# Page numbers of the second four samples' keys read into registers ahead, and two samples' keys moved from GpSimd's loads to SyncE's

**Trace summary.** How to read it: one execution, slowest core, us unless ns; L and a number is a source line. 1 busy time by engine, 2 the same in 40 slices (tenths; PEclk the granted TensorE clock), 3 DMA queues, 4 the chain that set the end, 5 groups by cost and what they waited for, 6 DMA issues and landing times.

```text
span 1181.5 us, 22958 instructions
## 1 busy us (share of the span) xinstructions
PE 1139.1 (96%) x8076; PEld 1081.8 (92%) x8076; DVE 897.6 (76%) x1599; ACT 604.6 (51%) x1159; POOL 614.6 (52%) x515
## 2 busy tenths in 40 slices
PE   7999999989999999999999999999799999998998
PEld 5699989977899999999999999999689899997998
DVE  6577456754686699999958878886489788886886
ACT  5445364532353454554556777765345455554552
POOL 2422134441000287877687777113658788888630
PEclk9999899999999999999999999999889999999999
DMA  7773439777665367777776666679579999998993
GB/s 247 272 229 92 135 97 325 243 225 259 197 239 176 99 181 176 167 170 188 175 184 140 168 152 170 177 238 344 196 259 350 313 329 312 317 316 272 337 340 120
DMA packets 129683, 263.64 MB, mean 223 GB/s; under 512 B 34656, under 2 KB 69024, under 8 KB 128992
## 3 DMA queue, kind: packets, MB, share of 16 engines
q1 hardware_dynamic: 90000, 208.08, 53.1%
q0 software_dynamic: 36848, 50.69, 17.2%
q10 hardware_dynamic: 2720, 3.40, 0.8%
HBM read 246.18 MB, written 20.09 MB: 225 GB/s over the span
## 4 chain that ended last, share of the span: by engine, by line
PE 84%; DVE 5%; issue 4%; ACT 2%; another core or an unknown queue 2%; POOLq 1%; DMA 1%; POOL 0%; ACTq 0%; DVEq 0%
PE ps L2311 27%; PE ps L2386 16%; PE ps L2316 14%; PE ps L2393 9%; PE ps L1857 2%; PE ps L2021 2%; PE ps L1877 2%; PE ps L2124 1%; PE ps L1943 1%; PE ps L2360 1%; PE ps L2112 1%; PE ps L1884 1%; PE ps L2129 1%; PE ps L2341 1%
## 5 line engine op out<-in xcount | busy, mean ns | idle before, releaser
L1060 ACT ACTIVATE w_hi<-ring 128x1024 fp32r<-128x1024 f32 x280 | 296.9, 1060 | 354.6 <-issue 174.6
L1557 DVE TENSOR_TENSOR w_lo<-ring,w_hi 128x1024 fp32r<-128x1024 f32 x271 | 330.4, 1221 | 122.3 <-ACT w_hi L1060 78.2
L2311 PE MATMUL ps<-h_hi,w_hi 128*128 128x288 f32 x1088 | 294.9, 299 | 0.5 <-ACT w_hi L1060 0.5
L2311 PE MATMUL ps<-h_lo,w_hi 128*128 128x288 f32 x1024 | 277.3, 295 | 0.0
L676 POOL DMA_INDIRECT gates<-arena x128 | 240.6, 1879 | 69.7 <-issue 48.1
L2311 PEld LDWEIGHTS ps<-h_hi,w_hi 128*128 128x128 f32 x1088 | 205.5, 189 | 1.2 <-ACT w_hi L1060 1.0
L2311 PEld LDWEIGHTS ps<-h_lo,w_hi 128*128 128x128 f32 x1024 | 192.5, 188 | 0.0
L2316 PE MATMUL ps<-h_hi,w_lo 128*128 128x288 f32 x1088 | 168.0, 297 | 2.2 <-DVE w_lo L1557 2.2
L687 POOL DMA_INDIRECT arena<-in_v,aux x88 | 120.2, 1366 | 86.4 <-PE ps L2360 49.1
L2386 PE MATMUL ps<-h_hi,w_hi 128*128 128x448 f32 x672 | 154.0, 372 | 6.3 <-issue 5.5
L2316 PEld LDWEIGHTS ps<-h_hi,w_lo 128*128 128x128 f32 x1088 | 152.2, 189 | 2.7 <-DVE w_lo L1557 2.7
(11 more groups left out here) (379 smaller groups left out, 1998.8 us busy)
## 6 DMA issues: line engine op xcount, KB each, us to landing
ring<-in_uT SPq DMA_DIRECT2D x128, 512.0 KB
ring<-in_v SPq DMA_DIRECT2D x128, 512.0 KB
ring<-in_wout SPq DMA_DIRECT2D x32, 512.0 KB
ring<-in_wT SPq DMA_DIRECT2D x28, 512.0 KB
gates<-aux SPq DMA_DIRECT2D x32, 256.0 KB, 6.2
ring<-in_wtok SPq DMA_DIRECT2D x8, 512.0 KB
act_kept<-arena SPq DMA_DIRECT2D x32, 128.0 KB
aux<-gates SPq DMA_DIRECT2D x16, 256.0 KB
```

The costliest lines, as they stand in the source:

```text
L1060: act.activation(w_hi[e % 2][:, :], ring[:, (W_O + e) % RING, :], ACT.Copy).then_inc(S["w_high"], 1)
L1557: dve.tensor_tensor(w_lo[e % 2][:, :], ring[:, (W_O + e) % RING, :], w_hi[e % 2][:, :].bitcast(F32), ALU.subtract)\
L2311: last = pe.matmul(ps[:, bank, 0:NT], w_hi[e % 2][:, k * P:(k + 1) * P], mov[:, k, :], start=(k == 0 and mov is mov_hi), stop=False, skip_ ...
```

**Timings so far.**

- three runs: 1177.38, 1196.87, 1206.50 us (median 1196.87)
- profiled execution: 1183.23 us, span 1181.5 us, mean granted TensorE clock 0.985
- TensorE busy: 1139.1 us (96%)
- VectorE, ScalarE, GpSimd busy: 897.6, 604.6, 614.6 us
- chain that ended last: PE 84%, DVE 5%, issue 4%, ACT 2%, DMA 1%
- key pages of all samples: 32 issued by SyncE, 32 by GpSimd, 64 KB each

**Task.**

```python
def gather_pages(pool, page_table):
    g = pool[page_table]                       # 8 pages of 128 positions for each sample
    return g.reshape((g.shape[0], g.shape[1] * g.shape[2]) + pool.shape[2:])

# in block(), for the samples:
past = {'ks': gather_pages(cache_slc_k[layer], page_table), ...,
        'kw': cache_win_k[layer], ...}
s_s = jnp.einsum('bqgrd,bqgkld->bqgrkl', q_r, k_g) * scale      # selected branch
o_win = window_cached(qr, kw, vw, past['kw'], past['vw'], start) # window branch
```

**Change tried.** The four pages of the pieces h = 0 of samples 6 and 7 are issued by SyncE instead of GpSimd. SyncE reads the page numbers of these two pieces and of the four pieces h = 1 of samples 4 to 7 (24 in all) in one run, two slots of the ring earlier than it issues the first of these transfers. Its order of issue is then h = 1, h = 0 of samples 6 and 7, and the windows. The two moved pieces count on the semaphore `k_in{b}_1`, so that the product with them waits until all pieces of the sample are there.

```diff
+BY_SP = (6, 7)
...
+        def page_of(eng, at):
+
+            return eng.value_load(ptab[0:1, at:at + 1], min_val=0, max_val=NPOOL - 1)
+
-        def load_keys(eng, b, h):
+        def load_keys(eng, b, h, pages=None):
...
             for p in range(4):
-                at = b * PAGES + 4 * h + p
-                page = eng.value_load(ptab[0:1, at:at + 1], min_val=0, max_val=NPOOL - 1)
+                page = pages[b, h][p] if pages else page_of(eng, b * PAGES + 4 * h + p)
                 eng.dma_start(kplaces[b % 4][h][:, p * P:(p + 1) * P], A["cache_slc_k"][bass.ds(page, 1)].rearrange("o p c -> (o p) c"))\
-                    .then_inc(S[f"k_in{b % 4}_{h}"], 16)
+                    .then_inc(S[f"k_in{b % 4}_{1 if b in BY_SP else h}"], 16)
...
+                if i == w_mg(14) - 2:
+                    known = {(b, h): [page_of(sp, b * PAGES + 4 * h + p) for p in range(4)]
+                             for h, b in [(0, b) for b in BY_SP] + [(1, b) for b in range(4, NB)]}
                 if i == w_mg(14):
-                    for h in (1, 2):
-                        for b in range(4, NB):
-                            load_keys(sp, b, h)
+                    for h, by in ((1, range(4, NB)), (0, BY_SP), (2, range(4, NB))):
+                        for b in by:
+                            load_keys(sp, b, h, known)
...
-            for b in (4, 5, 6, 7):
+            for b in (4, 5):
                 load_keys(pool, b, 0)
...
                         if h < 2:
-                            pe.wait_ge(S[f"k_in{b % 4}_{h}"], (80 if h else 64) * (b // 4 + 1))
+                            n = (80 if h else 64) * (b // 4 + 1)
+                            pe.wait_ge(*((S[f"k_in{b % 4}_1"], 80 + 64 + 80) if b in BY_SP else (S[f"k_in{b % 4}_{h}"], n)))
```

More of the change, by code:

```diff
@@ L354, in program @@
         row_sems = [["v_in0", "v_in1", "xc_in0", "k_in1_0", "xc_in3"], ["k_in0_0", "k_in2_0", "xc_in1", "k_in3_0", "xc_in5"]]
-        row_base = [[16 * 9 * (SETB - 1), 16 * 9 * SETB, 256, 16 * 4 * 2, 256], [16 * 4 * 2, 16 * 4 * 2, 256, 16 * 4 * 2, 256]]
+        row_base = [[16 * 9 * (SETB - 1), 16 * 9 * SETB, 256, 16 * 4 * 2, 256], [16 * 4 * 2, 16 * 4, 256, 16 * 4, 256]]
         st = aux[:, STATS:STATS + 96]
```

**Outcome.** Slower: a run takes 1.3% more time than it did.

The changed kernel takes 1204.57 us (median of ten, 1193.24 to 1218.69); the kernel before, timed beside it, takes 1192.06 us (median of ten, 1177.38 to 1206.5). The ratio is 1.0126, with a 95% interval of 1.0073 to 1.0178. The change makes the kernel about 12 us slower.

What follows compares the result with a forecast made beforehand. The prediction took TensorE to bound the kernel and counted a gain of 3 us (0.25%) at the second set of scores. With runs spreading over 29 us, it set 1191 us by where the next runs fall, range 1178 to 1205.

Steps and rivals of the forecast that it cites:

- GpSimd issues sample 7's last page 0.3 us before TensorE asks for it: Second set of scores: GpSimd's issue at 260.57 us was taken as late, with TensorE standing 3.41 us until 265.41.
- A read costs 0.4 us; 24 take 10 us: SyncE's queue: a page-number read, recorded at 0.27 us, was put at 0.4 us, the 24 reads at about 10 us.
- Some 5 us of it lie in waits that SyncE had anyway: SyncE's queue: some 5 of the reads' 10 us fall in existing waits; first page near 247 instead of 242.3 us.
- A page without its read takes 0.65 us; the windows end near 265: SyncE's queue: 24 pages at 0.65 us take 15.6 us and end near 262.5 us, the windows near 265.
- So TensorE waits one or two microseconds less: Second set of scores: TensorE asks at 261 us and still waits, but one or two microseconds less than 3.4 us.
- GpSimd's last page leaves earlier, and that removes a wait: GpSimd's queue: its last key becomes sample 5's, eight issues earlier, near 251.5 us, which removes the late issue.
- The strongest way to the other side: SyncE's reads and pages run longer, windows near 270 us, TensorE waits 5 us longer at a lower clock: 1201 us.
- The gain reaches the end because TensorE is busy behind it: After the second set of scores: TensorE is busy, its 1.11 us wait for VectorE moves along, the 3 us gain survives.

**Why the prediction was wrong.**

The prediction was 1191 us, slightly faster, with a range of 1178 to 1205 us. The changed kernel took 1204.57 us, and the kernel before 1192.06 us. The time lies inside the range, which was drawn from the spread of the runs and so says nothing for the mechanism. The direction was wrong: the ratio of 1.0126 (1.0073 to 1.0178) is clearly on the slow side.

**Main cause.** The 24 reads of page numbers stand in a busy part of SyncE's queue, and that place is what costs. With the same reads and the same moved pages, and only the reads put into an idle gap of that queue 90 us earlier, the time fell from 1204.57 us (1207.02 us in a second set of runs) to 1196.81 us; with most expert gathers of the last stage left out of both kernels it fell from 1174.01 to 1166.60 us. With no page moved at all, 16 reads at the late place took 1206.49 us and in the gap 1191.08 us, against 1193.02 and 1191.35 us of the kernel before. So the place is worth 7 to 15 us in three pairs of kernels, and the loss was 12 us. Some 7 us of it are traced to the wait at the scores; how the rest comes about is open.

**How it works at the scores.** The 24 reads keep SyncE for 14.6 us, its first key page goes out 8.5 us later than in the trace before, and the last windows are issued near 266 us, while TensorE asks for the keys at 262.8 us. It stood for 7.72 us, until a window issued by 265.13 us had landed at 271.47 us; before it stood for 3.41 us. The stretch of the scores was 14.5, 15.7 and 16.0 us in three traces of kernels with the change's loads, 8.9, 8.3 and 7.1 us in three with those of the kernel before, 8.7 us with only SyncE's own reads early, and 4.6 and 5.8 us with the moved pages and early reads. So the change loses some 7 us there (15.4 against 8.1 us in the mean; 5.6 us in the first pair of traces), and with the reads in time it would gain some 3. From the end of these scores to the first product of the last stage, the table of values, 555.5 to 557.3 us pass in all eleven traces: what is lost or gained at the scores arrives there whole.

Step by step:

- *GpSimd issues sample 7's last page 0.3 us before TensorE asks for it.* Misread: the issue is at 260.57 us, and TensorE asks when its six products end, at 262.00 us. It waited because this page took 4.8 us from its issue to landing. The conclusion, that an earlier issue removes the wait, does not hang on it.
- *A read costs 0.4 us; 24 take 10 us.* Wrong in size: 14.6 us, 0.61 us each, and 0.58 us (14.0 / 24) in a second trace. The row of 0.27 us per read is not its cost: two short records that the profile has beside each read (0.147 and 0.018 us) bring it to 0.43 us, near the forecast's 0.4, and 0.15 to 0.18 us more pass that no record shows. The Trainium skill gives, on the page "DMA: Bandwidth & Descriptors" under "Latency and other measured facts", a floor of about 600 ns for a `tensor_load`. The traces agree, with 0.58 to 0.61 us each in a run of 24. By that figure the estimate for the run would have been 14.4 us.
- *Some 5 us of it lie in waits that SyncE had anyway.* About right. Counted from the first product of the first set's scores, which free the places, the first page went out 3.0 us later in the kernel before and 9.3 and 11.7 us later in two traces of the change. So reads of 14.6 and 14.0 us delayed it by 6.3 and 8.7 us, and 5 to 8 us lay in waits. The first page was forecast near 247 and went out at 250.85 us.
- *A page without its read takes 0.65 us; the windows end near 265.* Nearly right, by two errors that cancel: 0.53 us a page (0.59 in a second trace), and the last window's issue ends at 266.08 us.
- *So TensorE waits one or two microseconds less.* This is the step that failed. It let the wait end at 263 to 264 us, when by its own sum the key pages have been issued (262.5 us) and the windows have not (265 us). But the moved pieces of samples 6 and 7 count on the semaphore on which their second pieces and windows count, and the product waits for the full count, so it waits for a window that is issued behind all 24 pages. By the forecast's own windows near 265 us, and the 3.3 us (median) that a window took to land in the trace before, the wait from 262 us on would have been some 6 us. Measured were waits of 7.72, 9.17 and 9.56 us in three traces, against 3.41, 1.55 and 2.15 us in three of the kernel before; the window that ended the first took 6.3 us to land, at a DMA share of 0.89.
- *GpSimd's last page leaves earlier, and that removes a wait.* Right: its last key page went out at 252.79 instead of 260.57 us. With the reads early all 24 products ran without a wait in 4.57 us, and in a second trace with a wait of 1.18 us for a window.
- *The strongest way to the other side*: windows near 270 us, TensorE 5 us longer at a lower granted clock, 1201 us. This is what happened, with windows at 266 us and a granted clock of 0.69 instead of 0.86 in 262 to 274 us. The forecast named it and gave it no chance of its own.
- *The gain reaches the end because TensorE is busy behind it.* Right up to the last stage, by the 555.5 to 557.3 us above, and not for that stage. It was 349.4 and 364.9 us long in two traces of the same kernel before, 348.2 us with own reads early, and 368.5 to 372.6 us in five traces of kernels with late reads or moved pages. With most expert gathers left out, the kernels before and after had 340.1 and 332.6 us, and with a start 8.1 us later the median was 0.3 us later.

**What stays open.** Of the 12 us, some 7 are lost at the scores; the rest is in the last stage, where two traces of the same kernel before differ by 15.5 us, so that single traces can't place it. Two kernels show the gap most plainly. The one with 16 late reads and no page moved takes 13 us more than the kernel before, though its stretch of the scores is only 2 to 3 us longer (10.7 us) and the way from there to the last stage is no longer at all. The one with moved pages and early reads reaches the last stage 6.7 us sooner than the first trace of the kernel before, yet its median of 1196.81 us lies over all five medians of that kernel (1190.69 to 1194.34 us); six times don't show that as a loss, but no gain is seen either. That much of the spread comes with the gathers is supported by leaving them out: 7 us for the kernel before in place of 22 us, and VectorE's waits in that stage for something that the profile doesn't name sum to 0.8 to 8.8 us in three traces, against 18.2 to 47.3 us in the eight with all gathers. That this also takes away the change's loss (1174.01 against 1173.68 us, with room for a few us either way in six times each) fits an interplay of the gathers with the time of arrival. How a shift of a few microseconds at 260 us makes this stage longer is not settled.

**What to carry to other kernels.**

Reading page numbers ahead doesn't make the reads cheaper: it moves them, so put the run into a gap of that queue at least as long as 0.6 us per read, and read the gap from the timeline. When work moves to another queue or to another semaphore, follow the last of the transfers that the waiting product counts on, not the one that was moved, and add the time to landing. Where one trace of the last stage can differ by 15 us from the next, judge a local change by its own stretch and by pairs of kernels, and time it with many runs.

**What the runs showed of the hardware that was not expected.**

A run of reads on SyncE's queue with no use between them is not overlapped: 24 took 14.6 us, though each is recorded with 0.27 us (0.43 us with the two records that go with it). A page's issue with its read took 1.09 us and without it 0.53 to 0.63 us in seven traces, and a read alone 0.58 to 0.62 us, so the two add up whether they alternate or not.

In the last stage VectorE can wait long after the last load's bytes have moved. In the changed kernel it waited 21.5 us at a stretch for something that the profile doesn't name, up to 996.78 us. SyncE had issued its last load before that at 974.15 us, its queue moved 0.52 MB, one load, up to 978 us, and the next issue came at 998.03 us. It is no mark of the change: the kernel before did the same in its second trace, with a wait of 21.2 us up to 969.76 us, a last load issued at 948.59 us and moved by 954 us. In both cases GpSimd's gathers went on meanwhile. The queues in 986 to 996 us (queue, kind: packets, MB, share of 16 engines), first of the changed kernel, then of the first trace of the kernel before, which had no such wait there:

```profile
q0 software_dynamic: 453, 1.27, 43.8%
```
```profile
q1 hardware_dynamic: 537, 1.95, 63.2%
q0 software_dynamic: 373, 1.02, 29.6%
```

What VectorE waits for was not found.
